# Two LRU gates from one 64x128 matrix per block, on alternating halves of the TensorE array

## What was changed

The two gate matrices of a block of 64 inputs stand side by side in one 64x128 matrix, the first gate on the left for the lower 64 partitions and on the right for the upper. A matmul has 64 rows; it gives both gates of one block of 64, and matmuls alternate between partitions 0 to 63 and 64 to 127. Matmuls keep their number (six for each block of 128 and 345 columns each). ScalarE takes four tanh for each group of 345 columns where it took two, each over 64 partitions; half of them write to other partitions than they read. The weights are one DMA of half the size.

```diff
     def gates(t):
-        jobs.extend(f"l{x}{t}:{g}" for x in "ab" for g in range(3))
+        jobs.extend(f"l{x}{t}:{g}" for g in range(3) for x in "ab")
...
-        WAX = GA[:, 0:2 * D].rearrange("p (i t m) -> p i t m", i=2, t=DT)
+        WAX = GA[:, 0:D].rearrange("p (t m) -> p t m", t=DT)
...
-            sp.dma_start(WAX[:, 0], I["wa"]).then_inc(S("wax_in"), 16)
-            sp.dma_start(WAX[:, 1], I["wx"]).then_inc(S("wax_in"), 16)
+            sp.dma_start(WAX, I["wax"]).then_inc(S("wax_in"), 16)
...
                 if t == 0:
-                    pe.wait_ge(S("wax_in"), 32)
-                for i, x in enumerate("ab"):
-                    for g in range(3):
+                    pe.wait_ge(S("wax_in"), 16)
+                for g in range(3):
+                    for i, x in enumerate("ab"):
                         name = f"l{x}{t}:{g}"
+                        r = slice(64 * i, 64 * i + 64)
                         begin(name)
-                        done(pe.matmul(bank(name)[:, 0:GRP], WAX[:, i, t], lb[2 + t % 2][:, g * GRP:(g + 1) * GRP],
+                        done(pe.matmul(bank(name)[:, 0:GRP], WAX[r, t], lb[2 + t % 2][r, g * GRP:(g + 1) * GRP],
                                        start=True, stop=True), name)
...
+                halves = ((slice(0, 64), "a"), (slice(64, P), "b"))
                 for g in range(3):
-                    ready(act, f"la{t}:{g}")
-                    ins = act_to(A[:, g * GRP:(g + 1) * GRP], bank(f"la{t}:{g}")[:, 0:GRP], ACT.Tanh,
-                                 bias=SCL[:, 1, t:t + 1], scale=0.5)
-                    freed(ins, f"la{t}:{g}")
-                for g in range(3):
-                    ready(act, f"lb{t}:{g}")
-                    ins = act_to(Ib[:, g * GRP:(g + 1) * GRP], bank(f"lb{t}:{g}")[:, 0:GRP], ACT.Tanh,
-                                 bias=SCL[:, 2, t:t + 1], scale=0.5)
-                    freed(ins, f"lb{t}:{g}")
-                read(act, f"la{t}:0")
-                read(act, f"la{t}:1")
-                read(act, f"la{t}:2")
+                    for r, x in halves:
+                        ready(act, f"l{x}{t}:{g}")
+                        act_to(A[r, g * GRP:(g + 1) * GRP], bank(f"l{x}{t}:{g}")[r, 0:GRP], ACT.Tanh,
+                               bias=SCL[r, 1, t:t + 1], scale=0.5)
+                    for (r, x), (other, _) in zip(halves, reversed(halves)):
+                        ins = act_to(Ib[r, g * GRP:(g + 1) * GRP], bank(f"l{x}{t}:{g}")[other, 0:GRP], ACT.Tanh,
+                                     bias=SCL[r, 2, t:t + 1], scale=0.5)
+                        freed(ins, f"l{x}{t}:{g}")
+                for x in "ab":
+                    for g in range(3):
+                        read(act, f"l{x}{t}:{g}")
...
                 for g in range(3):
+                    read(dve, f"la{t}:{g}")
                     read(dve, f"lb{t}:{g}")
```

More of the change, by code:

```diff
@@ L246 @@
     "xP": (P, DT, PRE), "xT": (P, DT, PRE), "xO": (P, DT, NO), "wch": (NU, P, DT * P),
-    "wlow": (P, DT, 48), "walpha": (RANK + 1, GH * DK), "wa": (P, DT, P), "wx": (P, DT, P), "pv": (P, DT, NV),
+    "wlow": (P, DT, 48), "walpha": (RANK + 1, GH * DK), "wax": (P, DT, P), "pv": (P, DT, NV),
     "pq": (P, CT, NQ), "gn": (P, 2), "tm": (P, 2, SH), "pmt": (P, PT + 2), "pmr": (P, PRE),
@@ L2029 @@
     wlow[:, 32:48] = w_in[:, C_LOW:C_LOW + RANK]
-    def blocks(w):
-        out = np.zeros((P, DT, P), np.float32)
-        for b in range(16):
-            r = slice(64 * (b % 2), 64 * (b % 2) + 64)
-            out[r, b // 2, r] = w[b]
-        return out
+    wax = np.zeros((P, DT, P), np.float32)
+    for b in range(2 * DT):
+        r = slice(64 * (b % 2), 64 * (b % 2) + 64)
+        pair_ = (i["lru_wa"][0, b], i["lru_wx"][0, b])
+        wax[r, b // 2] = np.concatenate(pair_ if b % 2 == 0 else pair_[::-1], 1)
     shared = {
@@ L2040 @@
         "walpha": np.concatenate([i["gla_w_alpha"][0], i["gla_b_alpha"]], 0),
-        "wa": blocks(i["lru_wa"][0]), "wx": blocks(i["lru_wx"][0]),
+        "wax": wax,
         "gn": np.ascontiguousarray(i["gla_norm"][0].reshape(2, P).T),
```

## What the kernel has to compute

```python
def rg_lru_branch(x_in, gate_in, h0, conv_buf, conv_w, conv_b, wa, ba, wx, bx, lam):
    b_, l_, _ = x_in.shape
    xc, new_buf = causal_conv(x_in, conv_buf, conv_w, conv_b)
    xb = xc.reshape(b_, l_, LRU_BLOCKS, LRU_BLOCK)
    r = jax.nn.sigmoid(jnp.einsum('blki,kij->blkj', xb, wa).reshape(b_, l_, LRU_WIDTH) + ba)
    i = jax.nn.sigmoid(jnp.einsum('blki,kij->blkj', xb, wx).reshape(b_, l_, LRU_WIDTH) + bx)
    log_a = -LRU_C * r.astype(jnp.float32) * jax.nn.softplus(-lam.astype(jnp.float32))
    a = jnp.exp(log_a)
    u = jnp.sqrt(-jnp.expm1(2.0 * log_a)) * (i * xc).astype(jnp.float32)
    a_cum, h_from_zero = lax.associative_scan(_lru_combine, (a, u), axis=1)
    h = a_cum * h0.astype(jnp.float32)[:, None] + h_from_zero
    y = h.astype(x_in.dtype) * jax.nn.gelu(gate_in)
    return y, h[:, -1], new_buf
```

## Baseline

| | before |
|---|---|
| median of 3 runs | 893.98 us (891.67 to 894.39) |
| the profiled execution | 895.22 us |
| span of its slowest core | 893.7 us (cores: 885.4 to 893.7) |
| PE busy | 862.3 us (96%) |
| weight loads (PEld) | 773.0 us (86%) |
| DVE busy | 363.8 us (41%) |
| ACT busy | 257.1 us (29%) |
| POOL busy | 37.3 us (4%) |

### One profiled run, no edit

One profiled execution on the slowest core, in us unless ns is written; L12 is line 12 of the kernel. 1 busy time (PEld: TensorE's weight loads), 2 busy tenths in 40 slices (PEclk: granted clock), 3 DMA queues, 4 the chain that ended last, 5 costly groups with the idle time before them and its releaser, 6 DMA issues.

```text
span 893.7 us, 15776 instructions; the slowest of 8 cores (885.4 to 893.7 us)
## 1 busy us (share of the span) xinstructions
PE 862.3 (96%) x5738; PEld 773.0 (86%) x5738; DVE 363.8 (41%) x599; ACT 257.1 (29%) x482; POOL 37.3 (4%) x64
## 2 busy tenths in 40 slices
PE   5799999999899999999999999999998999999996
PEld 4688999989787995669899999899858979999996
DVE  2554446767655332100156555646533131222211
ACT  1444266566676311002242221221021120100001
POOL 1300001111111000000000000000100000000000
PEclk9999999999998999999999999999999997999999
DMA  8975222223120434314533323333854934788884
GB/s 225 303 241 188 71 73 72 95 75 113 38 84 1 116 96 149 100 60 152 155 116 109 119 72 118 95 95 110 278 193 142 304 133 125 255 282 288 286 285 146
DMA packets 40653, 133.08 MB, mean 149 GB/s; under 512 B 6161, under 2 KB 8465, under 8 KB 40066
## 3 DMA queue, kind: packets, MB, share of 16 engines
q1 hardware_dynamic: 36930, 120.25, 42.4%
q0 software_dynamic: 1408, 7.11, 2.5%
q10 hardware_dynamic: 2240, 4.72, 1.9%
HBM read 127.51 MB, written 4.55 MB: 148 GB/s over the span
## 4 chain that ended last, share of the span: by engine, by line
PE 80%; ACT 5%; DVE 4%; DMA 4%; issue 3%; POOL 2%; DVEq 0%; SPq 0%; ACTq 0%; POOLq 0%
PE PS L632 30%; PE PS L613 16%; PE PS L776 5%; PE PS L737 5%; PE PS L1072 5%; ACT L L1084 4%; DMA W<-wch 3%; PE PS L662 3%; PE PS L604 2%; DVE L L1605 2%; PE PS L797 2%; POOL L L572 1%; PE PS L860 1%; PE PS L1041 1%; DVE L L1496 1%
## 5 line engine op out<-in xcount | busy, mean ns | idle before, releaser
L613 PE MATMUL PS<-Hh,Wh 128*128 128x344 f32 x416 | 134.5, 323 | 1.8 <-DVE Wl L1496 1.7
L613 PE MATMUL PS<-Hl,Wh 128*128 128x344 f32 x416 | 132.8, 319 | 0.0
L613 PE MATMUL PS<-Hh,Wl 128*128 128x344 f32 x416 | 132.8, 319 | 0.0
L632 PEld LDWEIGHTS PS<-hO,W 128*128 128x128 f32 x1024 | 125.8, 195 | 4.3 <-issue 2.4
L632 PE MATMUL PS<-hO,W 128*128 128x136 f32 x1024 | 127.7, 285 | 0.0
L632 PE MATMUL PS<-L,W 128*128 128x136 f32 x832 | 97.8, 279 | 0.3 <-DVEq L1936 0.3
L632 PEld LDWEIGHTS PS<-L,W 128*128 128x128 f32 x832 | 96.9, 190 | 1.1 <-issue 1.1
L613 PEld LDWEIGHTS PS<-Hh,Wh 128*128 128x128 f32 x416 | 78.1, 188 | 3.1 <-issue 3.0
L613 PEld LDWEIGHTS PS<-Hh,Wl 128*128 128x128 f32 x416 | 78.2, 188 | 0.0
L613 PEld LDWEIGHTS PS<-Hl,Wh 128*128 128x128 f32 x416 | 78.1, 188 | 0.0
L1084 ACT ACTIVATE L<-PS 128x336 f32<-128x336 f32 (+3 forms) x100 | 33.1, 368 | 69.8 <-PE PS L748 27.8
(11 more groups left out here) (281 smaller groups left out, 1223.3 us busy)
## 6 DMA issues: line engine op xcount, KB each, us to landing
W<-wch SPq DMA_DIRECT2D x211, 512.0 KB, 5.1
hX<-xP SPq DMA_DIRECT2D x4, 896.0 KB, 16.3
HTA<-xT ACTq DMA_DIRECT2D x5, 448.0 KB, 3.6
L<-xT ACTq DMA_DIRECT2D x3, 448.0 KB, 3.5
L<-memT SPq DMA_DIRECT2D x4, 256.0 KB, 6.8
k_scr<-GA POOLq DMA_DIRECT2D x4, 256.0 KB, 9.8
v_scr<-GA ACTq DMA_DIRECT2D x4, 256.0 KB, 4.8
L<-vs POOLq DMA_DIRECT2D x1, 1024.0 KB, 11.1
```

The costliest lines, as they stand in the source:

```text
L613: mm = pe.matmul(bank(f"{name}:{g}")[0:m, 0:n], A[:, k], X[:, k, c0:c0 + n], start=k + p == 0, stop=k == DT - 1 and p == 2)
L632: mm = pe.matmul(bank(job)[:, i * n:(i + 1) * n], raw(u)[:, k], X[:, k], start=k == 0, stop=k == DT - 1)
```

## Forecast, written ahead of the run

The prediction took the LRU blocks to be bound by a chain through ScalarE, VectorE and GpSimd. It added 15.7 us of tanh and took off 1 us for TensorE: 894 + 15.7 - 1 = 909 us, between 902 and 916.

## On the chip

The edit cost 3.2% of the run time.

The changed kernel takes 924.45 us (median of 4 runs, 922.97 to 926.28) beside 894.18 us for the kernel before: a ratio of 1.0319 with a 95% interval of 1.0241 to 1.0397. The profiled execution took 926.28 us; the span of its slowest core is 924.6 us, 30.9 us more than the 893.7 us of before.

A forecast was written before the change was run, and what follows sets the result against it.

The forecast's parts named there:

- The stretch is bound by the chain through ScalarE, VectorE and GpSimd, and not by TensorE, which looks nearly full: LRU blocks, about 120 to 275 us: waits run through ScalarE, VectorE and GpSimd until 238.5 us; TensorE has spare time.
- At most 3 us is won from overlapping matmuls: TensorE's gate records: only those at 238.65 and 256.56 us lie on the path, so overlap saves 0 to 3 us.
- A tanh over 64 partitions costs as much as one over 128: ScalarE's gate tanh: 345 elements per partition either way, so equal cost; the strongest opposing case was half, for 891 us.
- Each added tanh costs 0.44 us, so 2.6 us a block: ScalarE's gate tanh, twelve instead of six: (2.74 - 0.55) / 5 = 0.44 us each, 2.6 us a block on the chain.
- Only blocks 0 to 5 lie on the path, and blocks 6 and 7 hide theirs behind TensorE: 15.7 us: LRU blocks: added tanh cost 15.7 us in blocks 0 to 5; blocks 6 and 7, followed by TensorE's work, may hide theirs.

## Looking back

### Why the prediction was right in its direction and too small

The main cause: ScalarE takes the gates out of PSUM in twelve tanh over 64 partitions instead of six over 128, and these stand on a serial chain (tanh, exp, square, sqrt, scan, and then the next block's tanh) that sets the pace of the eight LRU blocks. Twelve took 6.74 us and six 2.74 us, 4.0 us more in each of the first six blocks; in the last two, where the six of before had waited for TensorE in between, it was 3.0 and 3.3 us more. The stretch from the first of these tanh to the last scan grew by 31.2 us and the span by 30.9 us. Splitting the tanh alone, with TensorE's work as before, cost the same (923.26 us beside 892.04 us for the kernel before in the same runs); TensorE's part of the change alone, with six whole tanh, cost nothing (892.2 us).

- *The stretch is bound by the chain through ScalarE, VectorE and GpSimd, and not by TensorE, which looks nearly full.* Right, but for about 1 us in each of the last two blocks (below). TensorE's part alone saved 12.5 us of its busy time and the kernel took the same time, while TensorE's waits for the chain rose from 5.9 to 14.9 us.
- *At most 3 us is won from overlapping matmuls.* Right. With TensorE's part alone they overlap (twelve records, two to a matmul, in 2.02 us instead of 3.65 us), and the kernel's time is the same: a ratio of 0.9989 to the kernel before (0.9971 to 1.0008). The Trainium skill states in TensorEngine Tiling (Array Packing), Key Properties, that different tiles can load weights and multiply in parallel; the trace agrees by those 2.02 us. The Trainium skill says in TensorEngine Tiling (Array Packing), PSUM Bottleneck, that tiling speeds up TensorE but not the evacuation of PSUM; here the evacuation even grew, from 2.74 to 6.74 us a block.
- *A tanh over 64 partitions costs as much as one over 128.* Right for a single one: 545 ns on the mean, beside 553 ns.
- *Each added tanh costs 0.44 us, so 2.6 us a block.* This term was too small: it measured 4.0 us for the tanh alone, and 4.25 us up to the start of the activation that follows them (6.84 us after the first tanh, 2.59 us before the change). The 0.44 us held the overlap of one tanh with the next. In the new order the partitions that are written change half at each step, and a tanh then starts only when the one before it has ended, 0.56 us later; so the six old ones became dearer as well. Ordering the twelve by half, which leaves three changes of eleven, gave 5.69 us in the first six blocks, and 916.6 us for the kernel. The Trainium skill says in ScalarE: Activation LUTs, What ACT_TABLE_LOAD costs, that back-to-back activations overlap by about 93 ns. The traces show 0.12 us where both halves stay, and none where the half that is read or written changes.
- *Only blocks 0 to 5 lie on the path, and blocks 6 and 7 hide theirs behind TensorE: 15.7 us.* This step failed too. The kernel's chain before did go over to TensorE at 238.65 us, but TensorE was ahead there by only about 1 us a block: the six tanh took 3.76 and 3.46 us in blocks 6 and 7, with their waits for TensorE, beside 2.74 us. After the change the chain runs through the scan of the last block (306.74 us) and the log-gates behind it, and goes over to TensorE at 311 us. In place of 15.7 us and nothing, blocks 0 to 5 cost 25.0 us (from the first tanh to the sixth scan) and blocks 6 and 7 cost 6.2 us (from there to the last scan), 31.2 us in all; the larger part of the miss is the cost of a tanh.

A step that decides for the whole is to read where a chain *will* end, not only where it ended: even the 2.6 us a block that were forecast are more than the 1 us by which TensorE was ahead.

### What to carry to other kernels

Take the cost of an evacuation by instructions and by free elements, not by partitions: halving the partitions halves nothing, and if a packing of TensorE makes two evacuations of one, ask first whether the evacuation stands on the path. Order partial-partition activations so that consecutive ones read the same half and write the same half. Where a chain and an engine run nearly level, a step added to the chain counts in every round, also in those where the profile before shows the other one ahead, less what it was ahead by (here about 1 us of 4).

### What was not expected of the hardware

- Two consecutive activations of 345 elements, each 0.53 to 0.57 us long, start 0.43 to 0.46 us apart when they read and write the same partitions, be it 128 or 64 of them. When the half that is read or the half that is written changes, the next starts 0.54 to 0.57 us after the one before. Another bias column, to which the six tanh of before also change at the fourth, does not do this. A hint stood in the profile before: pairs of 344-element copies to 16 partitions each, 0 to 15 and then 32 to 47, took 0.91 us, and pairs over 128 partitions 0.80 us. Both of these groups of 16 lie in the lower half, so that the change need not be one of halves. It may be the first partition that has to stay: in the changed kernel the first of the twelve tanh (partitions 0 to 63) started 0.10 us before a 0.43 us activation over 128 partitions had ended. No run was made to separate the two.
- Float32 matmuls of 64 rows that alternate between the two halves of the array overlap: twelve records of 345 columns took 2.02 us, where twelve of 128 rows took 3.65 us, although a single record is as long as before (a median of 450 ns beside 452 ns).
- With the change TensorE's granted clock in the LRU stretch fell from 0.97 to 0.90. From 260 to 272 us, for one, it was 0.50, the lower of its levels (1.2 of 2.4 GHz), after TensorE had been busy for 1.3 us of the 4 us ahead and then not at all until 264 us. No run takes the clock apart from the waits. It has little to explain: with the tanh split alone the clock was 0.93, and the stretch from the first tanh to the last scan took 182.5 us beside 182.9 us with the change.
